# The four weight-block sums of each seven-product unit, made by VectorE instead of GpSimd

**Profiler page.** The page is one execution under the profiler, slowest core; times in us unless marked ns, Lnnn a source line. Parts: engine busy times, 40 slices in busy tenths (PEclk is TensorE's granted clock), DMA queues, the critical chain, the costliest instruction groups (busy, mean ns, idle before and its releaser), DMA issues.

```text
span 2907.9 us, 56195 instructions
## 1 busy us (share of the span) xinstructions
PE 2837.9 (98%) x21280; PEld 2770.5 (95%) x21280; DVE 1708.7 (59%) x2441; ACT 1131.7 (39%) x1683; POOL 312.1 (11%) x232
## 2 busy tenths in 40 slices
PE   7999999999999999999999999999999999999999
PEld 6999999898899999999999999998889999999998
DVE  4565746676645446656547565576665544474754
ACT  4332323555633333333333333335554333342324
POOL 1120201000000011111102021100000001030201
PEclk9999999999999999999999999999999999999999
DMA  3222223333222222222222223233332222223222
GB/s 120 72 89 87 88 72 99 90 93 89 81 80 87 87 84 68 95 72 96 79 81 81 88 73 100 75 89 90 89 109 67 79 87 94 73 74 101 73 87 91
DMA packets 299061, 249.22 MB, mean 86 GB/s; under 512 B 20644, under 2 KB 296308, under 8 KB 298920
## 3 DMA queue, kind: packets, MB, share of 16 engines
q1 hardware_dynamic: 296775, 242.44, 26.9%
q0 software_dynamic: 2144, 4.98, 0.5%
HBM read 240.04 MB, written 7.34 MB: 85 GB/s over the span
## 4 chain that ended last, share of the span: by engine, by line
PE 88%; DVE 5%; issue 3%; SPq 1%; DVEq 1%; ACT 1%; DMA 1%; POOLq 0%; ACTq 0%
PE ps L508 72%; PE ps L550 8%; DVE bl L1260 1%; PE ps L710 1%; DVE wlo L1251 1%; PE ps L650 1%; PE ps L649 1%; PE ps L648 1%; PE ps L728 1%; PE ps L690 1%; SPq L426 1%; DVE tmp L1225 1%; SPq L424 1%; PE ps L775 0%; PE ps L697 0%
## 5 line engine op out<-in xcount | busy, mean ns | idle before, releaser
L508 PE MATMUL ps<-hh,whi 128*128 128x288 f32 x4480 | 967.9, 298 | 14.2 <-DVE wlo L1219 8.1
L508 PE MATMUL ps<-hh,wlo 128*128 128x288 f32 x4480 | 961.3, 296 | 0.0
L508 PE MATMUL ps<-hl,whi 128*128 128x288 f32 x4480 | 961.1, 296 | 0.0
L875 ACT ACTIVATE whi<-wraw 128x1024 fp32r<-128x1024 f32 (+1 forms) x388 | 403.8, 1041 | 1144.4 <-PE ps L508 1118.0
L508 PEld LDWEIGHTS ps<-hh,whi 128*128 128x128 f32 x4480 | 724.1, 189 | 17.8 <-DVE wlo L1219 6.1
L508 PEld LDWEIGHTS ps<-hl,whi 128*128 128x128 f32 x4480 | 723.8, 189 | 0.0
L508 PEld LDWEIGHTS ps<-hh,wlo 128*128 128x128 f32 x4480 | 723.7, 189 | 0.0
L1219 DVE TENSOR_TENSOR wlo<-wraw,whi 128x1024 fp32r<-128x1024 f32 (+1 forms) x388 | 466.8, 1203 | 388.5 <-ACT whi L875 387.7
L1268 DVE TENSOR_TENSOR tmp<-tmp,ps 128x576 f32<-128x576 f32 x128 | 96.4, 753 | 343.9 <-PE ps L508 343.5
L550 PE MATMUL ps<-bh,whi 128*128 128x288 f32 x896 | 267.0, 298 | 23.0 <-DVE wlo L1251 18.9
L550 PE MATMUL ps<-bh,wlo 128*128 128x288 f32 x896 | 266.7, 298 | 0.0
(11 more groups left out here) (333 smaller groups left out, 3607.5 us busy)
## 6 DMA issues: line engine op xcount, KB each, us to landing
wraw<-in_ffn_w_in SPq DMA_DIRECT2D x88, 1024.0 KB
wraw<-in_ffn_w_out SPq DMA_DIRECT2D x32, 1024.0 KB
wraw<-in_w_in SPq DMA_DIRECT2D x28, 1024.0 KB
wraw<-in_w_in SPq DMA_DIRECT2D x56, 512.0 KB
wraw<-in_ffn_w_out SPq DMA_DIRECT2D x16, 768.0 KB
wraw<-in_w_branch SPq DMA_DIRECT2D x24, 512.0 KB
wraw<-in_w_out SPq DMA_DIRECT2D x9, 1024.0 KB
kv<-in_cache_k SPq DMA_DIRECT2D x128, 64.0 KB, 1.8
```

The lines of the kernel that those rows point to most:

```text
L508: last = pe.matmul(ps[slot][:, half, 0:HF], weights, rhs[:, k, half * HF:(half + 1) * HF], start=(start and c == 0 and n == 0), stop=(stop ...
L875: act.activation(split_tile(into, j, rowwise), raw_tile(slot, j, rowwise), ACT.Copy).then_inc(hi_ready, 1)
```

**Old kernel.**

| what | value |
|---|---|
| median of 3 runs | 2904.15 us (2902.32 to 2904.93) |
| profiled execution, its own time | 2909.55 us |
| span of the profile | 2907.9 us |
| TensorE (PE) busy | 2837.9 us, 98% of the span |
| VectorE (DVE) busy | 1708.7 us, 59% |
| ScalarE (ACT) busy | 1131.7 us, 39% |
| GpSimd (POOL) busy | 312.1 us, 11% |
| granted TensorE clock, mean | 0.998 of full speed |
| GpSimd sums, `wsum<-wraw`, x64 of the 128 | 100.1 us, 1564 ns each |
| VectorE splits of sums, `wlo<-wsum,whi`, x128 | 114.0 us, 893 ns each |
| VectorE splits of raw blocks, `wlo<-wraw,whi`, x96 | 112.6 us, 1189 ns each |

**Reference program.**

```python
def swiglu(x, w_in, w_out):
    gate, up = jnp.split(x @ w_in, 2, axis=-1)
    return (jax.nn.silu(gate) * up) @ w_out

x = x + 0.5 * swiglu(rms_norm(x, p['ffn1_norm']), p['ffn1_w_in'], p['ffn1_w_out'])
...
x = x + 0.5 * swiglu(rms_norm(x, p['ffn2_norm']), p['ffn2_w_in'], p['ffn2_w_out'])
```

**Modification.**

`weight_sums` is removed from GpSimd. VectorE gets `weight_sum`, which makes one sum of a unit, 16 times per stage: sums 1 and 2 of the first unit after the gates tile i = 3, k = 1, sums 3 and 4 of it at k = 2 ahead of the split of product 0, and the sums of the later units one per iteration of `out_seven`, for product q + 6, behind the split of product q + 4. Each is preceded by a drain of VectorE. The wait for the unit's weights stands ahead of the first sum of a unit; the waits on `comb_lo` fall away, since VectorE's own order covers them.

```diff
--- before.py
+++ after.py
@@ -1241,6 +1241,19 @@
                                                      in1=chunk(hh, i * 4 + k).bitcast(F32), op0=ALU.mult, op1=ALU.subtract)\
                                 .then_inc(h_ready, 1)
 
+            def weight_sum(st, q, L):
+
+                u, m = divmod(q, 7)
+                if m not in (1, 2, 3, 4) or u > 3:
+                    return
+                base = st.first_unit + u
+                a11, a12, a21, a22 = (block_of(base % 2, kh, mh_) for mh_ in range(2) for kh in range(2))
+                x0, x1, op = ((a21, a22, ALU.add), (summed(0), a11, ALU.subtract), (a12, summed(1), ALU.subtract), (a11, a21, ALU.subtract))[m - 1]
+                dve.drain()
+                if m == 1:
+                    dve.wait_ge(unit_loaded[base % 2], L * (plan["layer_units"] // 2 * 32) + (base // 2 + 1) * 32)
+                dve.tensor_tensor(summed(m - 1), x0, x1, op).then_inc(wsum_ready, 1)
+
             def comb_split(st, g, q, L):
 
                 u, m = divmod(q, 7)
@@ -1268,6 +1281,9 @@
                         dve.tensor_tensor(two(pf[:, 0:N]), two(tmp[6][:, 0:N]), cols(st.slot(k)), ALU.mult).then_inc(freed[st.slot(k)], 1)
                         if k < 2:
                             split_ahead(st, k, L, i)
+                            if (i, k) == (3, 1):
+                                weight_sum(st_out, 1, L)
+                                weight_sum(st_out, 2, L)
                             continue
                         c = 2 * i + k - 2
                         dve.drain()
@@ -1289,6 +1305,9 @@
                         if i < 3:
                             split_ahead(st, k, L, i)
                         else:
+                            if k == 2:
+                                weight_sum(st_out, 3, L)
+                                weight_sum(st_out, 4, L)
                             comb_split(st_out, g, 2 * k - 4, L)
                         moving_lo(g, 4 + 3 * kk, M_T2, M_T3 + 1, kk, two(tmp[2][:, 0:N]), L)
                         if i == 3:
@@ -1324,6 +1343,7 @@
                                 .then_inc(freed[st.slot(k0)], 1)
                         if q + 4 < 28:
                             comb_split(st, g, q + 4, L)
+                            weight_sum(st, q + 6, L)
                         elif q == 25:
                             split_ahead(st, 2, L, 1)
                         elif q == 27:
@@ -1726,24 +1746,8 @@
                         pool.wait_ge(sq_ready, base + (m + 1))
                         pool.tensor_tensor(tmp[6][:, 0:N], tmp[6][:, 0:N], tmp[2 + m % 2][:, 0:N], ALU.add).then_inc(sq_added, 1)
 
-            def weight_sums(st, g, L):
-
-                for u in range(4):
-                    base = st.first_unit + u
-                    slot = base % 2
-                    a11, a12, a21, a22 = (block_of(slot, kh, mh_) for mh_ in range(2) for kh in range(2))
-                    wait_apart(pool, unit_loaded[slot], L * (plan["layer_units"] // 2 * 32) + (base // 2 + 1) * 32)
-                    for j, (x0, x1, op) in enumerate(((a21, a22, ALU.add), (summed(0), a11, ALU.subtract), (a12, summed(1), ALU.subtract),
-                                                      (a11, a21, ALU.subtract))):
-                        if u:
-                            wait_apart(pool, comb_lo, L * 96 + (24 * g + 6 * u - 4 + j))
-                        pool.tensor_tensor(summed(j), x0, x1, op).then_inc(wsum_ready, 1)
-                        pool.drain()
-
             add_squares(0)
             with pool.Fori(0, DEPTH) as L:
-                for part in range(2):
-                    weight_sums(S["ffn1"][part][1], part_no(0, part), L)
                 add_squares(L * 24 + 8)
                 fv, pr, st = S["fv"], S["pair"], S["state"]
 
@@ -1783,8 +1787,6 @@
                         dst = out[:, bass.ds(L, 1), :, :].rearrange("s l r n -> (s l) r n")
                         pool.dma_start(dst, frow[r:r + n * SB, :]).then_inc(f_stored, 16)
                 add_squares(L * 24 + 16)
-                for part in range(2):
-                    weight_sums(S["ffn2"][part][1], part_no(2, part), L)
                 add_squares(L * 24 + 24)
 
 
```

**Effect.** The edit hardly moved the run time (-0.2%).

Over 20 runs of each, the kernel takes 2901.79 us (median, 2894.88 to 2905.3) with the change and 2907.16 us (2902.32 to 2912.7) without it. The ratio is 0.998, with a 95% interval of 0.9973 to 0.9987: a small gain of about 5.4 us. In a later comparison, with 11 runs of the changed kernel and 15 of the one before on one chip, the ratio was 0.9976 (0.9967 to 0.9985).

The account below looks back on a forecast made before the run. TensorE, busy 98% of the span, sets the time. About 1.3 us per stage gives 10 us over eight stages, less 1 us for waits behind x updates: 2895 us, range 2889.5 to 2901.

Parts of the forecast that it names:

- The competition: At a stage's start, a split beside a GpSimd sum takes 1.79 us, without 0.68; product 3's split regains about 1.1 us.
- the later waits of a stage: Splits of products 3 and 4 come in time, so the 0.91 us wait goes, and a smaller one between.
- a stretched pair of VectorE operations: At a stage's start, each stretched pair, such as the 2.21 us one, gets back some 0.7 us.
- The first wait: Two sums ahead of product 0's split make product 2's about 0.4 us later; TensorE's wait grows from 1.46 to about 1.9.
- VectorE's later work in a stage: Four sums bring 7.7 us per unit of 11.2 to 10.7; it just fits, with 1 us off the gain for waits.
- The step that failed: In a stage, TensorE's first wait costs about 0.4 us more; later a product of 12 matmuls takes about 1.6 us.
- the mechanism forecast: Product 4 of a stage starts at 299.2, not 300.59: about 1.3 us per stage, 10 us over eight stages.
- The rival that was named: Splits behind x updates about 0.6 us late in most of 32 units, 19 us; chance 0.07 for slower by over 0.2%.

Follow-up runs that it names:

- the kernel with a lengthened wait: Kernel before, with two small unread VectorE operations ahead of the split of product 2, GpSimd keeping the sums: 2917.32 us, ratio 1.0037.

**Why the forecast missed: the gain was halved by TensorE's clock.**

**The main cause of what was measured.** Taking GpSimd's sums away from VectorE's side is worth about 20 us: with GpSimd's sums of three of four units cut to one column, and no other change, the kernel took 2887.5 us against 2907.9. The change as made kept only some 5 to 8 us of that (20-run medians 2901.8 against 2907.2; 5.4, 7.3 and 7.8 us in three comparisons). Two things gave the rest back. Two of the sums stand on VectorE just ahead of the split of product 0 and delay TensorE at product 2, by 1.1 us or more per stage against the kernel in which they stand earlier. And behind that longer wait TensorE's clock falls to half in 11 of 24 stages, which is worth about 5.8 us of the kernel's time (2900.6 us against 2894.8 with the wait filled). With those two sums one tile earlier, VectorE doing all 16 as before, the kernel took 2887.4 us.

**The competition: right.** The forecast read from the trace before that a split took 1.79 us beside a GpSimd sum and 0.68 us alone, and expected the later waits of a stage to go. They went: 24 waits became 8, and the split takes 0.69 us. The Trainium skill, page "SBUF — State Buffer", section "SBUF: two separate sides", says that a VectorE operation with two SBUF inputs and a GpSimd operation that reads SBUF lock each other out for a whole instruction. The trace agrees: before, a GpSimd sum ran from 295.38 to 297.05, and the split that started at 295.82 ended at 297.61, 0.56 us after the sum. It holds throughout that trace: in all 80 cases where a sum had started first, the 128x512 split ended 0.54 to 0.56 us after it, and in all 64 where the split had started first, the sum ended 1.14 to 1.16 us after the split; alone they take 0.68 and 1.28 us. One size was read too low: a stretched pair of VectorE operations took 2.21 us before and takes 1.12 with no full GpSimd sum beside it, 1.1 us less where the forecast had 0.7.

**The first wait: right in size in most stages.** TensorE's wait for the split of product 2 was to grow from 1.46 to about 1.9 us, and in that stage measured 1.91. Over the eight stages it was 1.89 to 2.27 us; it grew by 0.55 us in the mean and by 0.83 and 0.84 in the first and the fifth, where 0.4 was forecast.

**VectorE's later work in a stage: it fitted, better than feared.** One us was set aside for late splits behind the updates of x. None came: in all profiles of the changed kernel each stage has one wait, and 40.1 us of work in a stage of 47.0 leave room.

**The step that failed.** The forecast's sum priced the longer first wait at its length, 0.4 us, and took a product to last 1.6 us whatever went before. Behind that wait the granted clock fell from 2.4 to 1.2 GHz for 3.4 us in 5 of 8 stages of one profile and in 3 of 8 of two others; the matmuls then start 0.24 us apart and not 0.13, and a stage lasts 48.5 us, in one profile 48.8, in place of 47.0. In the profile before, every stage has a clock of 1.00 behind waits of 1.43 to 1.56 us at product 2, which made the clock look like a constant. But that profile held the warning elsewhere: outside the stages a wait of 1.86 us was followed by 3.41 us at the half clock, as its timeline and its windows show (the last three figures of the window are granted clock, DMA share and GB/s).

```profile
1479.96 0.53 PE L508 MATMUL ps<-hh,whi 128*128 128x288 f32 x2 [1.86 <-DVE wlo L1219]
...
1480.70:1484.10 3.40, 3.40 (x17) 3.40 (x15) 1.00 (x1) 0.59 (x1) 0.00 (x0) 0.50 0.22 66
```

A forecast wait of 1.9 us is as long as that one. What shows the cost is the changed kernel with 11 unread matmuls in that wait: VectorE's work is the same, and so is the moment at which the wait ends (5.28 us after the first matmul of the second stage in both), no stage has the half clock, and on one chip it took 2894.8 us against 2900.6 without them, 13.1 us below the kernel before; on another chip it was 11.1 us below (2896.8 against 2907.9). The same trick in the kernel before, with no clock to save, changed nothing (2907.6 against 2908.3). So the mechanism forecast was worth about 9 us within the stages (391.1 to 382.0 us), or 1.14 per stage where the sum had 1.3, and the clock took about 6 us (6.6 in the stages of the first two profiles, 5.8 by the medians on one chip). What is left, about 3 us, is less than the 5.4 measured, which points to a few us gained outside the stages, for which the forecast had no term: with the clock kept up the kernel gained 11 to 13 us, not 9. That the forecast gain missed by under 4 us is in part luck, as these two errors have opposite signs.

The Trainium skill, page "TensorE: Matmul & The Clock Gate", section "What's actually happening", says that the array's clock has only these two states and that a monitor sets them by how busy the array has been, running on its own and not starting with the kernel. The traces agree on the states, as no third level stands in any. That the same wait of 1.9 us brings the half clock in one stage and not in another fits a monitor that runs on its own, and does not prove it.

**The starting point.** Three runs before gave 2904.15 us; twenty gave 2907.16. The forecast of 2895 us was an absolute time built on the first number, 3 us low. With a spread of 10 us among single runs, a range of 11.5 us rested on too narrow a base. A time of 2901.79 missed the range's end of 2901 by less than that shift; the forecast gain, 9 us against 5.4, would have been too large all the same, though with the right starting point the time would have lain in the range.

**The rival that was named** (splits late in most units, 2913 us) did not occur. The one that mattered, the clock, was not named.

**What stays open.** Which stages get the half clock differs between executions. At product 2, none of the 48 waits of up to 1.56 us brought it in the ten profiles of this kernel and its variants, 11 of 24 waits of 1.89 to 2.45 us in the changed kernel did, and 3 of 8 of 2.16 to 2.54 us in the kernel with a lengthened wait. Elsewhere in these profiles the shortest wait with a half clock behind it was 1.79 us. What decides a single case was not tested. Open too is where the few us outside the stages come from: there the six profiles in which VectorE makes the sums took 2511.0 us in the mean, and the four in which GpSimd does 2515.2, with ranges that overlap.

**What to carry to other kernels.**

When work moves from a competing engine onto the one that feeds TensorE, its place counts more than its amount: 16 sums per stage cost nothing in slack, and two of them ahead of the first split cost over 1 us of waiting (1.91 us against 0.79). Look for idle time of that engine one tile earlier before putting anything between a result and the split that waits for it. And do not price a wait of TensorE by its length alone where it grows past what the profile has shown harmless: look through the whole profile, not only the stages that change, for waits as long as the new one and at the granted clock behind them, and count what a stretch at half clock costs there.

**What the runs showed of the hardware.**

- In the 20 runs of the changed kernel the time goes with the mean granted clock: the six runs at 0.997 averaged 2898.8 us, the four at 0.996 2900.9, the seven at 0.995 2902.2, the three at 0.994 2904.7. Each half-clock stretch in the middle of the kernel lasted 3.41 us and cost a stage of the changed kernel 1.5 to 1.9 us.
- TensorE doing 88 more matmuls (11 in each of eight waits) made the changed kernel 5.8 us faster by the medians on one chip, and 64 more in the kernel before cost nothing.
- A half clock can be free: in the kernel with a lengthened first wait two of the three stages that had it were as long as their neighbours, since the slower matmuls only used up waits that came next.
- The same sum of 128x512 elements takes GpSimd 1.28 us at the least and VectorE 0.69 us. On GpSimd, the 25 sums of 128x4 elements that no VectorE operation overlapped took 0.21 us each, and those beside VectorE operations up to 0.76 us (0.53 to 0.59 at the start of the second stage), so most of that time is contention and not a fixed cost.
- When a split on VectorE and a sum on GpSimd (both with two SBUF inputs) overlapped, the one that started later ended a fixed time after the other, 0.54 to 0.56 us for the split and 1.14 to 1.16 us for the sum, in 144 cases.
